# A mixture of experts in 128-row blocks: third product one block late, second in 512 columns, gated rows added by DMA in DRAM

### What does this kernel compute?

```python
def hier_moe(h, w_rg, b_rg, w_re, b_re, w_e1, w_e3, w_e2):
    ...
    # top group per token, top 2 of its 4 experts
    gate = (onehot_g[:, :, None] * (p_sel[:, None] * e_gate)[:, None, :]).astype(h.dtype)
    y = jnp.zeros((n_tok, D), h.dtype)
    for g in range(N_GROUPS):
        a = jnp.einsum('nd,edf->nef', t, w_e1[g])      # 1024 -> 512
        u = jnp.einsum('nd,edf->nef', t, w_e3[g])      # 1024 -> 512
        y = y + jnp.einsum('nef,efd->nd', jax.nn.silu(a) * u * gate[:, g, :, None], w_e2[g])
    return y.reshape(B, S, D)
...
x = x + hier_moe(rmsnorm(x, ln_ffn), ...)
return rmsnorm(x, ln_final)
```

### What was edited?

The third product of a block is issued after the first two products of the next block. The weights of w_e2 are split in every block, behind the third product that reads the old ones. The second product is one of 512 columns. The gate goes into the slot table and scales the evacuation; the rows are then added by indirect DMA onto the residual rows in DRAM. The tail loads these sums and norms them.

```diff
-    slot_d = nc.dram_tensor("slot_table", (SLOTS, 2), I32).ap()
-    y_d = nc.dram_tensor("expert_rows", (2 * SEQ + SLOTS, D), F32).ap()
-    x1_d = nc.dram_tensor("x1_rows", (SEQ, D), F32).ap().rearrange("(t p) d -> t p d", p=P)
+    slot_d = nc.dram_tensor("slot_table", (SLOTS, 3), I32).ap()
+    sum_d = nc.dram_tensor("summed_rows", (SEQ + P, D), F32).ap()
+    x1_d = sum_d.rearrange("(t p) d -> t p d", p=P)
...
-                for q in range(NQ):
-                    sp.wait_ge(e_lo, e * NQ + q + 1)
+                for q in range(4):
+                    sp.wait_ge(e_lo, e * 4 + q + 1)
+                    load_piece(e + 1, q)
+                for q in range(4, NQ):
+                    sp.wait_ge(w2_kept, e * 2 + q - 3)
...
-            sp.wait_ge(e_lo, E * NQ)
+            sp.wait_ge(w2_kept, 2 * E)
+            sp.wait_ge(table_set, 16 * 2 * NT)
+            tot = sp.value_load(cum_i[0:1, E - 1:E], min_val=E, max_val=MAXB)
+            sp.wait_ge(y_stored, (tot + 2) * 16)
+            sp.wait_ge(xb_in, (tot + 2) * 16)
             for i in range(NT):
                 sp.dma_start(x1[:, i, :], x1_d[i]).then_inc(x_in[i], 16)
-            sp.wait_ge(table_set, 16 * 2 * NT)
-            tot = sp.value_load(cum_i[0:1, E - 1:E], min_val=1, max_val=MAXB)
-            sp.wait_ge(y_stored, (tot + 1) * 16)
-            for i in range(NT):
-                for c in range(2):
-                    at = c * SEQ + i * P
-                    sp.dma_start(yg_t[i][c], y_d[at:at + P, :]).then_inc(yg_in[i], 16)
...
-            pool.wait_ge(routed, 1)
+            pool.wait_ge(weighed, 2)
...
-            tot = pool.value_load(cum_i[0:1, E - 1:E], min_val=1, max_val=MAXB)
-            with pool.Fori(0, tot) as b:
-                pool.wait_ge(xt_ready, b + 2)
-                rows_of(0, b + 2, b * 2 + 3)
+                    pool.wait_ge(y_stored, 32)
+            tot = pool.value_load(cum_i[0:1, E - 1:E], min_val=E, max_val=MAXB)
+            pool.wait_ge(xt_ready, 2)
+            rows_of(0, 2, 3)
+            load_tokens()
+            def add_rows(b, n):
+                pool.wait_ge(y_evac, b + 2)
+                rows_of(1, b, n)
+                g.indirect_dma_start(out=sum_d, out_offset=bass.IndirectOffsetOnAxis(ap=rows[:, 1:2], axis=0),
+                                     in_=yb, in_offset=None, compute_op=ALU.add).then_inc(y_stored, 16)
+            with pool.Fori(0, tot - 1) as b:
+                add_rows(b, b * 2 + 4)
+                pool.wait_ge(xt_ready, b + 3)
+                rows_of(0, b + 3, b * 2 + 5)
                 load_tokens()
-                pool.wait_ge(y_evac, b + 2)
-                rows_of(1, b, b * 2 + 4)
-                g.indirect_dma_start(out=y_d, out_offset=bass.IndirectOffsetOnAxis(ap=rows[:, 1:2], axis=0),
-                                     in_=yb, in_offset=None).then_inc(y_stored, 16)
+            add_rows(tot - 1, tot * 2 + 2)
...
+            def w2_hi_part(e, q, b):
+                act.wait_ge(moe_in[q], (e + 1) * 16)
+                act.wait_ge(y_ready, b + 1)
+                a(eparts[q][0], eraw[q], ACT.Copy).then_inc(w2_hi, 1)
...
+            def y_out(b):
+                act.wait_ge(y_ready, b + 1)
+                act.wait_ge(y_stored, (b + 1) * 16)
+                a(yb.rearrange("p (b n) -> p b n", b=2), psum[:, 2:4, :], ACT.Copy,
+                  scale=slot_rows[:, bass.ds(b, 1), 2].bitcast(F32)).then_inc(y_evac, 1)
+            def block_act(e, nxt):
                 b = act.snap(blk, min_val=0, max_val=MAXB)
                 act.wait_ge(a_ready, b + 1)
-                act.wait_ge(hh_done, b * 2 + 2)
+                act.wait_ge(hh_done, b + 1)
                 a(sg, psum[:, 0, :], ACT.Silu).then_inc(sg_done, 1)
                 if nxt is not None:
                     for q in range(2):
                         expert_hi(nxt, q)
-                for q in range(2):
-                    act.wait_ge(ht_ready, b * 2 + (q + 1))
-                    a(hhTs[0][:, KF // 2 * q:KF // 2 * (q + 1), :],
-                      psum[:, 6 + q, F // 2:F].rearrange("p (k s) -> p k s", k=KF // 2),
-                      ACT.Copy).then_inc(hhT_hi, 1)
                 x_hi(b + 2)
                 if nxt is not None:
                     for q in range(2, 4):
                         expert_hi(nxt, q)
-                act.wait_ge(y_ready, b + 2)
-                act.wait_ge(y_stored, (b + 1) * 16)
-                a(yb.rearrange("p (b n) -> p b n", b=2), psum[:, 2:4, :], ACT.Copy).then_inc(y_evac, 1)
-                if nxt is not None:
-                    for q in range(4, NQ):
-                        expert_hi(nxt, q)
+                y_out(b)
+                for q in range(4, NQ):
+                    w2_hi_part(e, q, b)
+                act.wait_ge(ht_ready, b + 1)
+                a(hhTs[0], psum[:, 6, :].rearrange("p (k s) -> p k s", k=KF), ACT.Copy).then_inc(hhT_hi, 1)
                 act.reg_add(blk, blk, 1)
...
+            y_out(act.snap(blk, min_val=E, max_val=MAXB))
             nc.scalar.preload_act_table_set("natural_log_exp_and_others")
             for i in range(NT):
-                act.wait_ge(moe_added, i + 1)
+                act.wait_ge(x_in[i], 48)
...
+            for c, w in enumerate((r1["w1"], r1["w2"])):
+                v.tensor_copy(token_ids[:, :, c, 2].bitcast(F32), w).then_inc(weighed, 1)
+            dve.wait_ge(ids_made, 6)
+            ended = hh[0:1, :].rearrange("p (b e) -> p b e", e=E)
+            link(v.tensor_tensor(ended, cum[0:1, :].unsqueeze(1).broadcast_to([1, MAXB + 1, E]),
+                                 block_no[:].unsqueeze(2).broadcast_to([1, MAXB + 1, E]), ALU.is_le))
+            block_e = tile_cnt[0:1, :, :].rearrange("p e t -> p (e t)")[:, 0:MAXB + 1]
+            link(v.tensor_reduce(block_e, ended, AX.X, ALU.add))
+            v.tensor_copy(expert_of[:], block_e).then_inc(routed, 1)
...
+            def w2_lo_part(e, q, b, keep):
+                dve.wait_ge(w2_hi, b * 2 + (q - 3))
+                dve.wait_ge(moe_in[q], (e + 1) * 16)
+                dve.wait_ge(y_ready, b + 1)
+                v.tensor_tensor(eparts[q][1], eraw[q], eparts[q][0].bitcast(F32), ALU.subtract).then_inc(w2_lo, 1)
+                if not keep:
+                    dve.wait_ge(w2_lo, b * 2 + (q - 3))
+                    dve.sem_inc(w2_kept, 1)
...
-            def block_dve(nxt):
+            def block_dve(e, nxt):
                 b = dve.snap(blk, min_val=0, max_val=MAXB)
                 if nxt is not None:
-                    expert_lo(nxt, 0, b)
+                    for q in range(2):
+                        expert_lo(nxt, q, b)
                 dve.wait_ge(sg_done, b + 2)
-                for q in range(2):
-                    cols = slice(F // 2 * q, F // 2 * (q + 1))
-                    dve.wait_ge(u_ready, b * 2 + (q + 1))
-                    v.tensor_tensor(hh[:, cols], sg[:, cols], psum[:, (1, 7)[q], 0:F // 2], ALU.mult).then_inc(hh_done, 1)
-                if nxt is not None:
-                    expert_lo(nxt, 1, b)
-                dve.wait_ge(ht_ready, b * 2 + 2)
-                dve.wait_ge(hhT_hi, b * 2 + 2)
-                v.tensor_tensor(hhTs[1].rearrange("p k s -> p (k s)").rearrange("p (q n) -> p q n", q=2),
-                                psum[:, 6:8, F // 2:F],
-                                hhTs[0].rearrange("p k s -> p (k s)").rearrange("p (q n) -> p q n", q=2).bitcast(F32),
-                                ALU.subtract).then_inc(hhT_done, 1)
+                dve.wait_ge(u_ready, b + 1)
+                v.tensor_tensor(hh, sg, psum[:, 1, :], ALU.mult).then_inc(hh_done, 1)
                 x_lo(b + 2)
                 if nxt is not None:
-                    for q in range(2, NQ):
+                    for q in range(2, 4):
                         expert_lo(nxt, q, b)
+                for q in range(4, NQ):
+                    w2_lo_part(e, q, b, nxt is None)
+                dve.wait_ge(ht_ready, b + 1)
+                dve.wait_ge(hhT_hi, b + 1)
+                v.tensor_tensor(hhTs[1], psum[:, 6, :].rearrange("p (k s) -> p k s", k=KF),
+                                hhTs[0].bitcast(F32), ALU.subtract).then_inc(hhT_done, 1)
                 dve.reg_add(blk, blk, 1)
...
-                if i < NT:
-                    dve.wait_ge(yg_in[i], 32)
-                    dve.wait_ge(x_in[i], 48)
-                    link(v.scalar_tensor_tensor(x1[:, i, :], yg_t[i][0], r1["w1"][:, i:i + 1], x1[:, i, :],
-                                                ALU.mult, ALU.add))
-                    v.scalar_tensor_tensor(x1[:, i, :], yg_t[i][1], r1["w2"][:, i:i + 1], x1[:, i, :], ALU.mult,
-                                           ALU.add).then_inc(moe_added, 1)
...
-            def in_product(o, w, e, q0, cols):
+            def in_product(o, w, e, q0):
                 for h in range(2):
-                    pe.wait_ge(e_lo, e * NQ + (q0 + h + 1))
+                    pe.wait_ge(e_lo, e * 4 + (q0 + h + 1))
```

(193 more changed lines are left out.)

8 lines of the change are left out of this document (removed).

### What does the profiler show before the change?

How to read it: one execution, slowest core, us unless ns; L and a number is a source line. 1 busy time by engine, 2 the same in 40 slices (tenths; PEclk the granted TensorE clock), 3 DMA queues, 4 the chain that set the end, 5 groups by cost and what they waited for, 6 DMA issues and landing times.

```text
span 1576.0 us, 21087 instructions
## 1 busy us (share of the span) xinstructions
PE 1395.8 (89%) x8165; PEld 1185.0 (75%) x8166; DVE 747.5 (47%) x850; ACT 637.7 (40%) x955; POOL 216.0 (14%) x300
## 2 busy tenths in 40 slices
PE   5999999899898879999998898922999999999980
PEld 4789998789744439999885598812888888888870
DVE  6554408511255543247104322871485444885557
ACT  6222324210366661046214311421564444775553
POOL 2000021000144420000000000424111111121110
PEclk7999999999999999999999899955999999999995
DMA  4111100211000041224010010455696666997678
GB/s 142 55 54 54 54 1 1 74 34 54 1 1 1 0 161 54 77 85 134 31 51 2 0 68 27 160 222 145 222 348 240 224 217 223 329 400 271 245 286 320
DMA packets 96153, 199.60 MB, mean 127 GB/s; under 512 B 4940, under 2 KB 39944, under 8 KB 96088
## 3 DMA queue, kind: packets, MB, share of 16 engines
q1 hardware_dynamic: 87784, 171.53, 30.8%
q0 software_dynamic: 8304, 27.17, 4.8%
HBM read 173.46 MB, written 25.22 MB: 126 GB/s over the span
## 4 chain that ended last, share of the span: by engine, by line
PE 80%; DVE 7%; issue 5%; ACT 4%; POOL 2%; DMA 1%; SPq 0%; POOLq 0%; DVEq 0%; ACTq 0%
PE psum L1501 14%; PE psum L1502 14%; PE psum L1503 14%; PE psum L1818 8%; PE psum L1809 6%; PE psum L1811 6%; PE psum L1810 6%; PE psum L1752 2%; PE psum L1683 2%; PE psum L1792 1%; PE psum L1684 1%; POOL slot_table L597 1%; PE psum L1488 1%; ACT work L868 1%; PE psum L1836 1%
## 5 line engine op out<-in xcount | busy, mean ns | idle before, releaser
L1501 PE MATMUL psum<-w_split,act_split 128*128 128x256 f32 x896 | 256.7, 286 | 10.8 <-DVE act_split L1254 5.0
L1502 PE MATMUL psum<-w_split,act_split 128*128 128x256 f32 x896 | 255.6, 285 | 0.0
L1503 PE MATMUL psum<-w_split,act_split 128*128 128x256 f32 x896 | 255.6, 285 | 0.0
L1809 PE MATMUL psum<-act_split,xT_split 128*128 128x256 f32 (+1 forms) x576 | 184.6, 321 | 2.6 <-DVE xT_split L1416 2.6
L1811 PE MATMUL psum<-act_split,xT_split 128*128 128x256 f32 (+1 forms) x576 | 184.4, 320 | 0.0
L1810 PE MATMUL psum<-act_split,xT_split 128*128 128x256 f32 (+1 forms) x576 | 184.4, 320 | 0.0
L1501 PEld LDWEIGHTS psum<-w_split,act_split 128*128 128x128 f32 x896 | 174.0, 194 | 12.8 <-DVE act_split L1254 5.9
L1502 PEld LDWEIGHTS psum<-w_split,act_split 128*128 128x128 f32 x896 | 174.0, 194 | 0.1
L1503 PEld LDWEIGHTS psum<-w_split,act_split 128*128 128x128 f32 x896 | 173.8, 194 | 0.0
L1501 PE MATMUL psum<-act_split,w_split 128*128 128x512 f32 x384 | 152.1, 396 | 9.3 <-DVE w_split L995 9.3
L1502 PE MATMUL psum<-act_split,w_split 128*128 128x512 f32 x384 | 151.4, 394 | 0.0
(11 more groups left out here) (295 smaller groups left out, 2360.5 us busy)
## 6 DMA issues: line engine op xcount, KB each, us to landing
expert_raw_b<-in_w_e SPq DMA_DIRECT2D x64, 1024.0 KB, 7.9
expert_raw_a<-in_w_e SPq DMA_DIRECT2D x32, 1024.0 KB, 5.4
arena<-in_w_in SPq DMA_DIRECT2D x14, 1024.0 KB, 5.4
arena<-in_x SPq DMA_DIRECT2D x16, 512.0 KB, 6.6
arena<-expert_rows SPq DMA_DIRECT2D x16, 512.0 KB, 10.0
arena<-in_w_out SPq DMA_DIRECT2D x4, 1024.0 KB, 5.0
arena<-in_w_mk SPq DMA_DIRECT2D x4, 1024.0 KB, 5.1
arena<-in_w_mv SPq DMA_DIRECT2D x4, 1024.0 KB, 4.9
```

The lines of the kernel that those rows point to most:

```text
L1501: te.matmul(o, lhs(0, k), rhs(0, k), start=(k == 0), stop=False)
L1502: te.matmul(o, lhs(0, k), rhs(1, k), start=False, stop=False)
L1503: last = te.matmul(o, lhs(1, k), rhs(0, k), start=False, stop=(k == n - 1))
L1809: te.matmul(o, xTs[0][:, k, :], w[0][:, k, cols], start=(k == 0), stop=False)
```

### How long did it take before?

| | |
|---|---|
| time, median of 3 runs | 1577.06 us (1576.25 to 1578.44) |
| span of the profiled execution | 1576.0 us |
| PE, DVE, ACT, POOL busy | 89%, 47%, 40%, 14% |
| last 24 matmuls of a block, start to start | 1453.09 to 1471.15: 18.06 us |
| PE busy in each of 22 stretches of 18 us, 1126 to 1522 | 18.00 us |
| DMA in the same stretches | 146 to 402 GB/s |
| last evacuation of a block (ACT) | starts at 1530.95, 1.02 us |
| norm of one tile in the tail, ACT (square, read, log, exp) | 1544.10 to 1545.81 |
| one VectorE pass over a tile in the tail, three for each tile | 1.28 us |
| DMA of expert weights, one 1 MB piece, issue to landing | 5.3 to 7.9 us |

### What was predicted before the run?

TensorE was taken to set the time through the 24 blocks. Terms -11.5 + 8 - 15 - 3 + 1.5 + 1.3 = -18.7 us, against 8 us lost to the new gather loop, gave 1566 us, range 1552 to 1592.

### Did it help?

New time over old: 1.0898, so slower.

The changed kernel takes 1718.8 us (median of 4, 1718.42 to 1719.6) beside 1577.13 us for the kernel before: a ratio of 1.0898, 95% interval 1.0885 to 1.0911. It is 9% slower. The profiled execution has a span of 1716.0 us.

A forecast was written before the change was run, and what follows sets the result against it.

The forecast's parts named there:

- the gather lands in time: Block loop: gather issued after 10.8 us lands 5.9 later, 16.7 against a block of 17.6; 8 us lost in all.
- the ring of third product, transposes, evacuation, addition and gather: Block loop: product 5.5, transposes 0.8, evacuation 1.2, index copy and addition 2.1, next index copy 1.2: 10.8 us before the gather.
- the margin of 0.9: Block loop: 16.7 us up to the gather's landing stays under the block's 17.6 by only 0.9.
- The prediction's own way to the slow side: Slow adding in DRAM makes the gather land after 9 us; block 19.8, kernel about 1611 us; slower overall had chance 0.24.
- the w_e2 split moves a block later: Splitting w_e2 in every block fits: VectorE's busiest block holds about 16.4 us of work.
- The second product in 512 columns: TensorE's second product in each block: 0.48 us saved a block, 11.5 in all; a block is 17.6 us.
- The idle time of TensorE ahead of the very last product: Last block: evacuation, then splitting the second weight half, leave TensorE idle some 8 us before the last product.
- The rounds of the tail: Tail: ScalarE's chain of 1.8 us a tile sets the pace instead of 3.7; 15 us saved over eight tiles.
- less work for each tile: Tail: two VectorE passes of 1.28 us per tile go away; 15 us saved over eight tiles.
- a shorter first wait: Tail: the first wait of 7.14 us shrinks by about 3.
- a later landing of the rows: Tail: the added rows land perhaps 1.5 us later.
- waiting for the weights ahead of the blocks: Before the blocks: waiting for the weights costs, by estimate, 1.3 us more.

### Why was the prediction wrong?

It said 1566 us, 1552 to 1592, faster; the kernel takes 1718.8 us against 1577.1.

**Main cause.** The change ties transfers to their own consumers in two orders of issue. GpSimd issues the gather of token rows only behind the addition of the last block's output, and the issuer of the weight loads holds the next expert's w_e1 and w_e3 back behind w_e2 pieces that come free a block later. With the gather put ahead of the addition alone the kernel took 1647.6 us, with the weight loads reordered alone 1677.6, with both 1575.4. Both orders mended, 143 us come back, with the products, the repeated split of w_e2 and the addition in DRAM all as the change made them.

**The step that failed: the gather lands in time.** The prediction saw the ring of third product, transposes, evacuation, addition and gather, and priced it at 10.8 us before the gather is issued, plus a landing of 5.9, the median of the kernel before: 0.9 us under the block's 17.6, so 8 us lost in all. Both terms were too small. From the end of an evacuation to the issue of the gather 5.1 us passed (1225.59 to 1230.70), where about 3.3 had been put down, and a gather beside weight transfers took 10.5 us, not 5.9. Even a turn whose gather landed in 5.6 us took 18.9 us, so the margin of 0.9 was gone before any traffic. The landings of the kernel before (us, least, median, longest) came from gathers issued at another point of the block, right behind the transposes:

```profile
DMA to landing us min/median/max: 4.2/5.9/7.9
```

The longest of them, 7.9, would already have made the ring 18.7 us by the prediction's own sum; the median hid it. The kernel before with this order of issue alone took 1675.8 us. The prediction's own way to the slow side, a landing of 9 us and 1611 us, named this ring but blamed a slow addition: with a plain write in its place the kernel still took 1696.2 us.

**What it did not see: the weight loads in one queue.** That the w_e2 split moves a block later was priced as VectorE time, 16.4 us of work in a block of 17.6, and that fitted: with both orders mended VectorE is busy 16.2 of 18 us where one-block experts follow each other. But the load of a piece waits for the split, and the loads are issued in one order. In the trace of the changed kernel the two w_e2 pieces of 1 MB go out as their splits end (1437.3 and 1440.0) and the four of w_e1 and w_e3 only behind them (1440.9 to 1446.0); those land after 11 to 15 us, their splits follow, and the turn takes 30 us while the DMA engines move 245 GB/s instead of 399. Reordering the loads alone gives back 41 us, and 72 us (1647.6 to 1575.4) once the gather is out of the way.

**The clock adds to it.** After a wait for a gather TensorE worked at half its clock for some microseconds. Three stretches of the changed kernel show it (start and end; length; busy us and count of TensorE, its weight loads, VectorE, ScalarE, GpSimd; granted clock, DMA share, GB/s):

```profile
1231.00:1241.00 10.00, 4.60 (x21) 3.47 (x19) 2.87 (x3) 0.00 (x0) 2.38 (x1) 0.92 0.98 320
1241.30:1246.00 4.70, 4.70 (x15) 4.04 (x16) 1.22 (x1) 1.02 (x1) 0.00 (x0) 0.50 1.05 399
1247.00:1250.00 3.00, 3.00 (x15) 2.40 (x14) 0.00 (x0) 0.00 (x0) 0.00 (x0) 1.00 1.05 386
```

TensorE stood still for 5.4 of the ten microseconds to 1241, then got 0.50, the level of 1.2 GHz, and matmuls of 512 columns came 0.43 us apart instead of 0.23. TensorE was busy 1441.6 us in the changed kernel (mean granted clock 0.92) and 1395.3 with both edits (0.95), for the same 7597 instructions: some 46 us of the loss are the same work at the lower clock, and the rest is standing still. The lower clock follows from the waits; no run separates the two.

**What held.** The second product in 512 columns: a block takes 17.7 us with both edits, 17.6 forecast. The idle time of TensorE ahead of the very last product: 8.1 us, some 8 forecast; but the product then starts at the lower clock, from 1533.8 to the evacuation at 1542.3, 8.5 us instead of 5.5, which was not forecast. The rounds of the tail: ScalarE's chain for eight tiles runs from 1694.98 to 1708.34, 1.7 us a tile, 1.8 forecast; the start of the first tile to the last VectorE pass takes 13.4 us instead of 27.5, 14.1 saved where 15 were forecast.

**What was mis-sized beside it.** The tail gave 12.0 us, not the 16.5 forecast (less work for each tile -15, a shorter first wait -3, a later landing of the rows +1.5). The first wait shrank by 3.9 us, from the landing of the last rows to the first tile. The last addition took 6.1 us from issue to landing (1685.2 to 1691.3) where the last write of the kernel before took 3.3, so +2.7. And 3.3 us stood in no term: from the start of the last VectorE pass to the end, which holds the last stores of the output, took 7.6 us (1708.38 to 1716.0) instead of 4.4 (1571.64 to 1576.0). The 1.3 us more that were put down for waiting for the weights ahead of the blocks did not come: the first product starts at 1093.9 instead of 1094.4. That is why the kernel with both orders mended only draws level: from the start of the last evacuation to the end it takes 32.9 us instead of 45.1, but that evacuation starts at 1542.3 instead of 1530.95, since the 8.1 us of waiting, the slow last product, gaps and low clock in the first block, and 4.4 us lost where weights fill the DMA engines (four intervals of 17.9, 19.6, 15.9 and 21.8, with the one wait of 2.2 us for w_e2 pieces) use up what the shorter blocks save. The 12.2 and the 11.3 cancel.

### What carries over to other kernels?

- Before a transfer is moved behind another in one engine's order of issue, write the ring out: what releases it, what waits for it, and whether the two meet. If they do, the period is the sum of the ring, transfer latency included, and it is compared with the block time; a margin of a microsecond is no margin.
- When a buffer is freed later than before, look at every load that stands behind that buffer's load in the same queue, not only at that load. Issue loads in the order in which their buffers come free.
- A landing time belongs to the moment of issue: the same gather landed in 5.6 and in 10.5 us in one kernel. Take it from transfers that ran beside the same traffic, and where there are none, reckon with at least the longest landing on record, not the median; here even the longest, 7.9, was too small.

### What did the runs show of the hardware?

- A gather of 512 KB by rows of 4 KB landed in 5.6 us with no weights in flight and in 10.5 us beside six pieces of 1 MB. The Trainium skill, "DMA: Bandwidth & Descriptors", section "Queues, rings and completion order", says that each DMA engine takes turns between the queues that have work for it, a packet at a time; both landings agree with that, as the gather is slowed by the load and does not wait for all of it (all six pieces at 400 GB/s take 15.7 us, by this case's rate).
- An indirect DMA that adds 512 KB onto rows in DRAM landed in 6.1 us (median), one that writes them at the same place in the order in 3.4. The moment counts here too: the kernel before, whose last write took 3.3 us, had a median of 6.9 for its writes, and with both orders mended the additions took 9.1.
- GpSimd's copy of 128 indices, 0.19 us by itself, took up to 2.25 us in the new order. One started at 1298.37, ran 2.24 us, and VectorE had begun two subtractions of 2.25 us at 1298.28. The Trainium skill, "SBUF — State Buffer", section "SBUF: two separate sides", says that the two engines share one pair of ports as an exclusive lock, which a VectorE instruction with two SBUF inputs takes against a GpSimd instruction that reads SBUF, and holds to its end; the trace agrees, as the subtraction has two and the copy ends as the first subtraction does (1300.6). The median of the 49 copies was 1.76 us in the changed kernel and 0.64 before; the gather's copy stands on the ring once in each block.
